# A hybrid decoder layer on eight cores: new instruction orders ahead of attention, and products of attention issued two units a step after a step without any

## What was changed

It gives all four orders ahead of attention new places, and changes the rules of attention's steps. Ahead of attention: POOL issues the five constant loads behind the first weights, and the loads of groups 5 and 3 before and behind the first token group's `IX`; tz jobs 4 to 15 stand one by one between the gate matmuls of their token group instead of behind them; two of the tv jobs go ahead of the gates; the last four SiLUs go ahead of the last `EA`, and the sigmoid of the branch gates (`SG`) ahead of z; a norm's matmul, root and product stand one job behind instead of two. In attention: behind a group's end a step has no products, then up to two units of products go in a step until the lag of 4 is reached again; scores may run 7 ahead; there are 8 probability buffers; output products go one or two a step, sets follow after 2 steps instead of 3, and the transposes and output products are due two steps later.

```diff
@@ tensor_order
+    o += [("MM", "tz", i, 0) for i in range(4)]
     for tg in range(1, 4):
-        o += [("MM", "tz", i, 0) for i in range(4 * tg - 4, 4 * tg)]
...
-        f = f[4:]
+        o += f[4:6]
         for c in range(4):
-            o += [("GA", c, tg)] + f[c:c + 1]
-    o += [("MM", "tv", i, 0) for i in range(12, 16)] + [("MM", "tz", i, 0) for i in range(12, 16)]
+            o += [("GA", c, tg), ("MM", "tz", 4 * tg + c, 0)]
+        o += f[6:8]
+    o += [("MM", "tv", i, 0) for i in range(12, 16)]
...
-        if n >= 2:
-            o.append(("NS",) + NORMS[n - 2])
+        if n >= 1:
+            o.append(("NS",) + NORMS[n - 1])
@@ scalar_order
-    o += [("EA", c, 3) for c in range(4)] + [("LN", c, 3) for c in range(4)]
     o += [("TZ", i) for i in range(12, 16)]
+    o += [("EA", c, 3) for c in range(4)] + [("LN", c, 3) for c in range(4)] + [("SG",)]
@@ vector_order
-        o += f[0:1] + [("CV", 2, tg), ("SC", 1, p)] + f[1:2] + [("CV", 3, tg)] + f[2:4] + [("SC", 2, p), ("SC", 3, p)] + f[4:]
+        o += f[0:1] + [("CV", 2, tg), ("SC", 1, p)] + f[1:2] + [("CV", 3, tg)] + f[2:4] + [("SC", 2, p), ("SC", 3, p)] + f[4:6]
+        o += [("XB", tg + 1)] * (tg < 3) + f[6:]
@@ gpsimd_order
-    o = [("W", 0), ("XC", 0, 0), ("W", 4)] + [("XC", c, 0) for c in range(1, 4)] + [("IX", c, 0) for c in range(4)]
+    o = [("W", 0), ("CP",), ("XC", 0, 0), ("W", 4)] + [("XC", c, 0) for c in range(1, 4)] + [("W", 5)]
+    o += [("IX", c, 0) for c in range(4)] + [("W", 3)]
@@ attn_slots
-N_PT = 6
+N_PT = 8
...
-        u = units[s_n] if s_n < n_units and s_n - pv_n <= LAG else None
+        u = units[s_n] if s_n < n_units and s_n - pv_n < N_PT - 1 else None
...
+        mine = []
+        while len(mine) < 2 and pv_n < s_n:
+            pv = units[pv_n]
+            if pv["first"] and t < pv_from:
+                break
+            if not held and s_n - pv_n <= LAG:
+                break
+            if pv["last"] and pv["grp"] > N_T and owner[pv["grp"] - N_T] not in freed:
+                break
+            mine.append(pv)
+            pv_n += 1
+            if pv["last"]:
+                pv_from = t + 2
+                break
+        for k in range(max((2, 1, 1)[len(mine)], 2 * (len(fill) > 12))):
...
-                    om_from = t + 3
+                    om_from = t + 2
...
-                    at(t + 5, ("TR", p))
-                    at(t + 7, ("OMS", p))
+                    at(t + 7, ("TR", p))
+                    at(t + 9, ("OMS", p))
```

More of the change, by code:

```diff
@@ L128, in tensor_order @@
             o += f[2:4]
-        f = f[4:]
+        o += f[4:6]
         for c in range(4):
-            o += [("GA", c, tg)] + f[c:c + 1]
-    o += [("MM", "tv", i, 0) for i in range(12, 16)] + [("MM", "tz", i, 0) for i in range(12, 16)]
+            o += [("GA", c, tg), ("MM", "tz", 4 * tg + c, 0)]
+        o += f[6:8]
+    o += [("MM", "tv", i, 0) for i in range(12, 16)]
     o += [("MM", "z", c, tg) for tg in range(4) for c in range(4)]
     o += [("C0",), ("C1",), ("C2",)]
-    for n in range(26):
+    for n in range(25):
         if n < 24:
@@ L154, in scalar_order @@
         p = tg - 1
-        o += [("TZ", i) for i in range(4 * tg - 4, 4 * tg)]
+        o += [("TZ", i) for i in range(4 * p, 4 * p + 4)]
         o += [("EA", 0, p), ("EA", 1, p), ("BA", 0, tg), ("EA", 2, p), ("BA", 1, tg), ("EA", 3, p), ("BA", 2, tg), ("LN", 0, p),
@@ L177, in vector_order @@
 def vector_order():
-    o = [("XB", 0)] + [("CV", c, 0) for c in range(4)]
+    o = [("XB", 0)] + [("CV", c, 0) for c in range(4)] + [("XB", 1)]
     for tg in range(1, 4):
@@ L183, in vector_order @@
         f = [("KC",) + j[1:] if j[0] == "kc" else ("TV", j[1]) for j in fillers(tg)]
-        o += [("XB", tg), ("CV", 0, tg), ("CV", 1, tg), ("SC", 0, p)]
-        o += f[0:1] + [("CV", 2, tg), ("SC", 1, p)] + f[1:2] + [("CV", 3, tg)] + f[2:4] + [("SC", 2, p), ("SC", 3, p)] + f[4:]
+        o += [("CV", 0, tg), ("CV", 1, tg), ("SC", 0, p)]
+        o += f[0:1] + [("CV", 2, tg), ("SC", 1, p)] + f[1:2] + [("CV", 3, tg)] + f[2:4] + [("SC", 2, p), ("SC", 3, p)] + f[4:6]
+        o += [("XB", tg + 1)] * (tg < 3) + f[6:]
     o += [("TV", i) for i in range(12, 16)] + [("SC", c, 3) for c in range(4)] + [("C0",)]
-    for n in range(2, 26):
-        o.append(("NR",) + NORMS[n - 2])
+    for n in range(1, 25):
+        o.append(("NR",) + NORMS[n - 1])
         if n == 5:
@@ L273, in attn_slots @@
             s_n += 1
-        pv = units[pv_n] if pv_n < n_units and (pv_n < s_n - LAG or (held and pv_n < s_n)) else None
-        if pv and pv["last"] and pv["grp"] > N_T and owner[pv["grp"] - N_T] not in freed:
-            pv = None
-        for k in range(4 if pv is None or pv["first"] else 1):
+        mine = []
[13 more added lines that the diff above has]
+        for k in range(max((2, 1, 1)[len(mine)], 2 * (len(fill) > 12))):
             if fill and t >= om_from:
@@ L283, in attn_slots @@
                     slots.append(("OE", om[1], om[2]))
-                    om_from = t + 3
+                    om_from = t + 2
                     if om[2] == 1 and om[1] + 2 < 16:
                         at(t + 4, ("XL", om[1] + 2))
-        if pv:
-            pv_n += 1
+        for pv in mine:
             slots.append(("PV", pv))
@@ L993, in gpsimd_program @@
         def gpsimd_program(pool):
-            for dst, src in ((wab, wa_d), (wib, wi_d), (posb[:], pos_d), (w2kb[:], w2k_d), (w2vb[:], w2v_d)):
-                pool.dma_start(out=dst, in_=src).then_inc(d_cp.sem, 16)
             pool.memset(vtok[:, :], 1.0).then_inc(g_ms.sem, 1)
@@ L1012, in gpsimd_program @@
                     pool.dma_start(out=wst[b][:, 0:8 * n], in_=w_in[:, 8 * c0:8 * (c0 + n)]).then_inc(d_w[b].sem, 16)
+                elif o[0] == "CP":
+                    for dst, src in ((wab, wa_d), (wib, wi_d), (posb[:], pos_d), (w2kb[:], w2k_d), (w2vb[:], w2v_d)):
+                        pool.dma_start(out=dst, in_=src).then_inc(d_cp.sem, 16)
                 elif o[0] == "W1":
```

11 lines of the change are left out of this document (5 added, 6 removed).

## The program it belongs to

```python
h = rms_norm(x, norm_g)
(lru_x, lru_z, q, k_c, v_c, k_s, v_s, k_w, v_w, nsa_z, gate_logits) = split_columns(h @ w_in)
lru = rg_lru(causal_dwconv(lru_x, conv_w, conv_b), ...)          # 512 channels
lru_out = lru * silu(lru_z)
nsa = g0 * compressed + g1 * selected + g2 * window              # 8 heads of 64, 2 groups of keys
nsa_out = nsa * silu(nsa_z)
x = x + concatenate([lru_out, nsa_out]) @ w_out
```

## Baseline

| | |
|---|---|
| median of 3 runs | 600.63 us (599.19 to 628.34) |
| the profiled execution | 602.38 us, its span on core 7, the slowest, 601.3 us |
| spans of the eight cores | 592.6 to 601.3 us |
| busy shares of core 7 | PE 77%, ACT 64%, DVE 45%, POOL 39% |
| mean granted TensorE clock, core 7 | 0.91 of 2.4 GHz |

### Profiler output for the unedited kernel

The page is one execution under the profiler, slowest core; times in us unless marked ns, Lnnn a source line. Parts: engine busy times, 40 slices in busy tenths (PEclk is TensorE's granted clock), DMA queues, the critical chain, the costliest instruction groups (busy, mean ns, idle before and its releaser), DMA issues.

```text
span 601.3 us, 10091 instructions; the slowest of 8 cores (592.6 to 601.3 us)
## 1 busy us (share of the span) xinstructions
PE 464.9 (77%) x3613; PEld 234.2 (39%) x3613; DVE 269.9 (45%) x600; ACT 383.2 (64%) x489; POOL 234.0 (39%) x208
## 2 busy tenths in 40 slices
PE   1559359779699997886676797888789797888875
PEld 0113124243253473332243354444445454445431
DVE  3474376986763002223423436355453544534422
ACT  3276476588284326778777496677768786787830
POOL 4024544565397710000205326053533525355330
PEclk9988688899698998999588698799989998999989
DMA  8884710000834010212910010220212220112223
GB/s 170 213 206 113 140 34 1 1 2 0 140 71 90 0 37 1 41 40 52 178 60 1 2 63 9 71 71 37 71 37 71 72 71 26 60 58 72 71 71 140
DMA packets 11373, 40.04 MB, mean 67 GB/s; under 512 B 1942, under 2 KB 2326, under 8 KB 10398
## 3 DMA queue, kind: packets, MB, share of 16 engines
q1 hardware_dynamic: 8414, 29.05, 15.5%
q0 software_dynamic: 2912, 10.34, 10.6%
HBM read 39.77 MB, written 8.39 MB: 80 GB/s over the span
## 4 chain that ended last, share of the span: by engine, by line
PE 48%; DVE 19%; ACT 16%; issue 9%; POOL 4%; DMA 3%; SPq 0%; DVEq 0%; ACTq 0%; POOLq 0%
PE ps L606 12%; PE ps L704 7%; PE ps L723 7%; PE ps L601 5%; PE ps L757 5%; DVE A L952 5%; PE ps L702 4%; ACT A L850 4%; DVE catT L884 2%; DMA A<-xg 2%; POOL A L1069 2%; DVE small L946 1%; ACT T L816 1%; POOL A L1054 1%; DVE small L947 1%
## 5 line engine op out<-in xcount | busy, mean ns | idle before, releaser
L850 ACT ACTIVATE A<-ps 128x1024 bf16<-128x1024 f32 (+1 forms) x222 | 211.7, 1035 | 76.1 <-PE ps L704 43.3
L606 PE MATMUL ps<-A 128*128 128x512 bf16 x512 | 127.6, 405 | 28.3 <-DVE catT L884 9.8
L723 PEld LDWEIGHTS ps<-vtok,A 128*128 128x128 bf16 x1648 | 79.5, 101 | 90.8 <-issue 54.3
L723 PE MATMUL ps<-vtok,A 128*128 128x65 bf16 x1648 | 87.7, 198 | 30.3 <-DVE A L952 29.0
L606 PEld LDWEIGHTS ps<-A 128*128 128x128 bf16 x512 | 50.5, 102 | 101.1 <-issue 58.5
L704 PE MATMUL ps<-A 128*128 128x512 bf16 x272 | 85.4, 397 | 5.5 <-DVE A L978 3.0
L1054 POOL TENSOR_SCALAR_AFFINE_SELECT A<-A 128x1024 bf16<-128x1024 bf16 x44 | 47.5, 1090 | 97.7 <-ACT A L850 97.6
L757 PE MATMUL ps<-A,catT 128*128 128x512 bf16 x128 | 45.5, 405 | 3.5 <-DVE catT L990 3.5
L702 PE MATMUL ps<-A 68*128 68x512 bf16 x140 | 45.4, 409 | 1.4 <-ACT A L850 0.6
L990 DVE TENSOR_TENSOR catT<-catT,ps 128x512 f32<-128x512 f32 x32 | 21.9, 684 | 49.9 <-PE ps L757 49.7
L757 PE MATMUL ps<-A 128*128 128x512 bf16 x128 | 40.8, 385 | 0.0
(11 more groups left out here) (102 smaller groups left out, 609.6 us busy)
## 6 DMA issues: line engine op xcount, KB each, us to landing
A<-xg SPq DMA_DIRECT2D x16, 512.0 KB, 9.7
catT<-xn SPq DMA_DIRECT2D x16, 512.0 KB, 3.5
y<-catT SPq DMA_DIRECT2D x16, 512.0 KB, 2.7
A<-w_in POOLq DMA_DIRECT2D x5, 1024.0 KB, 9.9
A<-w_out POOLq DMA_DIRECT2D x1, 2048.0 KB, 19.7
A<-A SPq DMA_DIRECT2D x6, 256.0 KB, 2.9
A<-w1k POOLq DMA_DIRECT2D x1, 1024.0 KB, 10.5
A<-w1v POOLq DMA_DIRECT2D x1, 1024.0 KB, 15.7
```

The source lines that it names most:

```text
L606: mm = pe.matmul(bank, wv[:, kc, off:off + 128], xb[kc][:, tgs(tg)], start=(kc == 0), stop=(kc == 7))
L723: mm = pe.matmul(OB[:, g * 512 + j * 65:g * 512 + (j + 1) * 65], P[:, c0:c0 + 128], vtok_v[:, 0 if u["kind"] == "s" else 1, u["kt"], g, :] ...
L850: act.activation(PT[u["idx"] % N_PT][ks, :], SB[u["idx"] % 2][ks, :], AF.Exp, scale=0.125)._wait_ge(*p_s.to(u["idx"] + 1)).then_inc(a_e.se ...
```

## A guess before measuring

Attention was taken as bound by ScalarE and TensorE, both 0.92 us a unit, with waits; ahead of it, mostly by chains. Terms of -1.5, -8.0, -2.7, -1.5, +1.3, -14, -28.5, -7.9 sum to -62.8: 602.4 to 540 us, range 512 to 575.

## Timing with the edit

The edit saved 5.1% of the run time.

The changed kernel takes 569.2 us (median of 4 runs, 567.2 to 591.2) where the kernel before, run beside it, takes 599.9; the ratio is 0.949, 95% interval 0.942 to 0.956. So it is faster by 5.1%, 31 us, inside the range on record, but 29 us short of the 540 forecast. The longest run of each kernel (591.2 and 628.3 us) fell in a slower state of the chip and is left out of the ratio.

| stretch (slowest core) | before | after | change | forecast |
|---|---|---|---|---|
| start to the first exponential | 289.45 | 265.92 | -23.5 | -26.4 |
| first exponential to the end of the last | 287.7 | 284.4 | -3.3 | -28.5 |
| from there to the end of the span (the tail) | 24.1 | 15.8 | -8.3 | -7.9 |

What follows compares the result with a forecast made beforehand.

Steps and rivals of the forecast that it cites:

- Constants: At the start: five constant loads moved behind the first weights no longer run beside the first x; -1.5 us.
- Group 5's weights: Ahead of the gates: the earlier load ends TensorE's 9.75 us wait, but VectorE's 8.03 counts as the gain; -8.0 us.
- tz between the gates: Gate path projections between gate matmuls: -2.7 us in the second token group, -1.5 in the third, +1.3 in the last.
- Norms: Normed projections before attention: norm one step behind instead of two makes TensorE the limit at 1.94 us a step; -14 us.
- Attention: From first to last exponential: steps of 220.8 us plus waits give 259.2 us against 287.7; -28.5 us.
- waits that remain, per round of three group ends: In attention: waits for products, around the compressed unit and for transposes, 1.6 us a round, 15 rounds, 24 us.
- Output products behind top-k: In attention: output products wait for VectorE's addition behind the top-k, 1.4 us in each of six rounds, 8.4 us.
- Catch-up: In attention: 44 steps with two units of products take 0.97, 1.19 or 1.41 us, by their output products.
- Tail: After the last transpose: two and a quarter sets of output products and additions instead of five; -7.9 us.
- The clock: Rivals on TensorE's granted clock in attention: 0.81 gives 577 us, chance 0.05; 0.50 gives 626 us, chance 0.03.
- Half clock: Rival: steps without products drop TensorE's clock to 0.50 in attention; at 60% of the units 626 us; chance 0.03.
- catch-up paid in full: Rival: each of 44 two-unit steps in attention costs a whole step, attention gains only 5 us, 563 us in all; chance 0.12.

## Looking back

### Why the prediction was right and wrong

The direction and the range were right, the sum was not: of -62.8 us, -35.2 came, and the forecast's own sign of being wrong, attention above 280 us, came too. Step by step:

- *Constants, -1.5.* Held, in the mean of the eight cores: the first gate comes 1.9 us earlier (31.8 after 33.7), the first tz job 1.6 (46.0 after 47.6), and with the constants in front again attention starts some 2 us later. On the slowest core the first tz job comes no earlier (47.83 after 47.75): its weights land 14.7 us behind their issue, and TensorE stands 1.25 us for them.
- *Group 5's weights, -8.0.* Held. TensorE no longer waits near 63 us, and the second group's sigmoids begin 7.9 us earlier (79.2 after 87.1).
- *tz between the gates, -2.7, -1.5 and +1.3.* In the second group it held: the SiLUs end 11.3 us earlier (89.8 after 101.05), where the terms up to there make 12.2. Behind that it failed, by 4 to 6 us: the third group's sigmoids begin 7.5 us earlier (118.8 after 126.4), the last group's only 5.3 (158.5 after 163.8). In the third, TensorE stands 4.68 us for VectorE's cast of x (91.48). For the last, the working left out the two tv jobs ahead of the gates, which push the first gate 3.1 us back (154.92 to 158.05); that this is what is lost there is read from the rows, no run moves them. z begins at 175.5 where the forecast had 170, and ends 8.6 us earlier instead of 12.4; and 2.2 of the 8.6 are z's own length (27.8 us in place of 30.0), at a granted clock of 1.00 over the stretch in place of 0.92. And what z waits for was named wrongly: not its weights alone, which could land earlier without effect, but ScalarE, which does the last SiLUs, exponentials, logarithms and SG first. That these "hide there too" was an error.
- *Norms, -14.* Held: products 1.95 us apart (238.27, 240.22), 14.9 us less from z's end to the first exponential, 13 to 16 back when undone.
- *Attention, -28.5.* Failed, and with it 25 of the 28 us missed. The step is "waits that remain, per round of three group ends": it took 1.6 us for each of 15 rounds, as if every round had enough units to cover its top-k, and 6 for the cold start. By its own count (64.8 us of steps, 4 x 1.6, 6, and two of the six waits of 1.4) unit 66 opens after 80.0 us; it opened after 99.2. In the first rounds, where the tiles between have one, two or three selected units, the chain from compressed products to masked scores sets the pace: 8.8 us with one unit beside it, before the change 9.5 with three. Every run with the old order of units opens unit 66 after 96.0 to 99.4 us on its slowest core, whatever its steps; without the empty steps the waits for a mask nearly go, and it is still 97.9. With the compressed groups a round earlier it is 93.7, and the two runs that change the mask's transpose and the sets as well got 11 to 12 of these 19 us back. That the empty steps push the compressed products back against the scores, and that the later transposes put L997 in front of the mask's, is read from the rows; no run moves the transposes back alone. The other 156 units took 185.2 us where the count gave 179.1.
- *Output products behind top-k, 8.4 in six rounds.* Seen as such: 9.8 us, six waits. What was missed is that it could be had back: 10 us of attention by one more step between sets.
- *Catch-up.* From unit 66 on the count, its waits included, was 6 us short; what a step with two units costs by itself is not shown. The rival that they are paid in full falls with the run that allows one unit.
- *Tail, -7.9.* 8.3 came, which is what its own terms give (15.5 us less 7.2).
- *The clock.* Neither rival came. From 356 us on, the grant in attention is 0.98, with TensorE busy 166 of 194 us. The Trainium skill, "TensorE: Matmul & The Clock Gate", section "Seeing it yourself", says that a whole die falls to 13/16 under dense matmuls of three of its cores. The trace doesn't agree: no core was granted 0.81 in attention, nor in z, where the slowest one had 1.00 over the stretch. Half clock was a rival for the steady part; it came in the first rounds instead, where the kernel before has it as well (0.51 from 327 to 341 us). The working counted it for the first dozen steps only.

The range held by its width, since the rivals reached to 575. The case on record as *catch-up paid in full* had attention at 283 us, 1 from the 284.4 measured, but for another cause: that was luck.

### What to carry to other kernels

A wait that is taken away by doing the work later shows up at whatever needs that work next: before costing a step as free, follow its result to the next consumer (here bank copy, top-k, mask, selected scores) and count what lies beside that chain in the shortest round, not in the mean one. Running ahead helps only with work that doesn't depend on the result; it also uses that work up. And a stretch that becomes free is worth what the next engine in line allows: look at what ScalarE does before the jobs, not only at the load that they wait for.

### What the runs showed of the hardware

The same 128 matmuls of z took 27.8 us on the slowest core of one profile and 30.4 on that of another, at granted clocks of 1.00 and 0.91 over the stretch. In the second, TensorE had stood 3.26 us ahead of them instead of 1.40, and the first 5.7 us went at 0.50; so 1.9 us more of waiting went with 2.6 us more of z behind it, and kernels that differ by 3 us can't be told apart by the slowest core of one profile. In attention's third round both kernels ran at 0.51 for 14 us, with and without a long wait for the mask. A version with earlier masks was granted 1.00 on its slowest core from 320 us to the end of its attention (the changed kernel 0.98 from 356 on).
